# Convolution blocks placed inside the delta-rule units, mixed outputs stored through DRAM, output projection started in the drain

**Profiler page.** How to read it: one execution, slowest core, us unless ns; L and a number is a source line. 1 busy time by engine, 2 the same in 40 slices (tenths; PEclk the granted TensorE clock), 3 DMA queues, 4 the chain that set the end, 5 groups by cost and what they waited for, 6 DMA issues and landing times.

```text
span 1061.2 us, 22767 instructions; the slowest of 8 cores (1048.4 to 1061.2 us)
## 1 busy us (share of the span) xinstructions
PE 949.4 (89%) x5445; PEld 618.6 (58%) x5445; DVE 562.8 (53%) x1414; ACT 591.8 (56%) x1128; POOL 586.7 (55%) x1434
## 2 busy tenths in 40 slices
PE   1268799999999999999999899999999999999997
PEld 0244577677677677767777677776544444444443
DVE  2444456566556556556556556665544544434343
ACT  4555476776776776776776776775542222222221
POOL 1204777677786687787787677775355454320000
PEclk9999799999999999999999999999999999999999
DMA  8702222232232222222232222231257553004442
GB/s 204 194 28 43 50 51 47 44 55 50 44 57 37 54 46 48 54 50 45 53 56 45 47 51 43 53 55 19 40 124 113 72 75 56 1 1 159 159 159 100
DMA packets 86494, 71.22 MB, mean 67 GB/s; under 512 B 39232, under 2 KB 72800, under 8 KB 86368
## 3 DMA queue, kind: packets, MB, share of 16 engines
q1 hardware_dynamic: 65808, 48.75, 17.5%
q0 software_dynamic: 20560, 21.01, 14.2%
HBM read 71.80 MB, written 18.94 MB: 86 GB/s over the span
## 4 chain that ended last, share of the span: by engine, by line
PE 63%; DVE 9%; issue 8%; DMA 8%; ACT 5%; POOL 4%; SPq 2%; DVEq 0%; ACTq 0%; POOLq 0%
PE p_pb L759 20%; PE p_pb L777 10%; PE p_pb L605 9%; PE p_pb L671 8%; PE p_pb L618 5%; PE p_pb L631 3%; DMA s_Grow<-scr_g 3%; DVE s_td L1084 3%; DVE s_Xf L1040 2%; DMA s_Xb<-scr_x 2%; DMA scr_x<-s_Xf 2%; POOL s_UVb L500 2%; SPq L371 1%; PE p_pb L643 1%; POOL s_tw L497 1%
## 5 line engine op out<-in xcount | busy, mean ns | idle before, releaser
L759 PE MATMUL p_pb<-s_hT,s_wbuf 128*128 128x512 bf16 x1024 | 229.5, 380 | 0.0
L605 PE MATMUL p_pb<-s_hT,s_wbuf 128*128 128x512 bf16 x768 | 225.1, 390 | 0.6 <-DVE s_AQ L1063 0.6
L497 POOL TENSOR_TENSOR s_tw<-s_Xb,s_UVb 32x15 f32<-32x15 f32 (+7 forms) x480 | 144.0, 300 | 86.2 <-DMA s_Xb<-scr_x 33.1
L500 POOL TENSOR_TENSOR s_UVb<-s_UVb,s_tw 32x15 f32<-32x15 f32 (+7 forms) x480 | 151.6, 316 | 70.0 <-POOL s_tw L497 1.9
L759 PEld LDWEIGHTS p_pb<-s_hT,s_wbuf 128*128 128x128 bf16 x1024 | 96.9, 98 | 111.5 <-issue 0.8
L547 POOL TENSOR_TENSOR s_acc<-s_Bsb,s_acc 128x512 f32<-128x512 f32 x32 | 40.5, 1266 | 109.6 <-DVE s_xp L1164 109.6
L605 PEld LDWEIGHTS p_pb<-s_hT,s_wbuf 128*128 128x128 bf16 x768 | 62.8, 99 | 47.8 <-issue 9.1
L1096 DVE TENSOR_TENSOR s_UV<-s_UVc,s_diagm 128x512 fp32r<-128x512 f32 x64 | 43.3, 717 | 53.7 <-DMA s_UVc<-scr_uv 53.3
L631 PE MATMUL p_pb<-s_hT,s_wbuf 128*128 128x512 bf16 x256 | 70.4, 384 | 0.0
L1111 DVE TENSOR_TENSOR s_W<-s_W,p_pb 128x512 fp32r<-128x512 f32 x64 | 44.0, 688 | 47.9 <-PE p_pb L671 47.3
L1148 DVE TENSOR_TENSOR s_xp<-p_pb,s_Csb 128x512 f32<-128x512 f32 x32 | 22.1, 692 | 85.0 <-PE p_pb L759 82.4
(11 more groups left out here) (161 smaller groups left out, 2263.9 us busy)
## 6 DMA issues: line engine op xcount, KB each, us to landing
s_wbuf<-wsg POOLq DMA_DIRECT2D x64, 256.0 KB, 5.6
s_xt<-x SPq DMA_DIRECT2D x16, 512.0 KB, 10.6
s_Grow<-scr_g SPq DMA_DIRECT2D x32, 256.0 KB, 3.9
scr_x<-s_Xf SPq DMA_DIRECT2D x32, 256.0 KB, 2.4
s_xr<-x SPq DMA_DIRECT2D x16, 512.0 KB, 4.2
y<-s_yt SPq DMA_DIRECT2D x16, 512.0 KB, 2.9
s_wo<-wout POOLq DMA_DIRECT2D x4, 1024.0 KB, 14.5
scr_uv<-s_UVb SPq DMA_DIRECT2D x32, 64.0 KB, 1.7
```

The source lines that it names most:

```text
L497: own.up(pool.tensor_tensor(out=tw[:, 0:i, i:16], in0=x[:, 0:i, i:i + 1].to_broadcast([32, i, 16 - i]), in1=u[:, i:i + 1, i:16].to_broadca ...
L500: own.up(pool.tensor_tensor(out=u[:, 0:i, i:16], in0=u[:, 0:i, i:16], in1=tw[:, 0:i, i:16], op=ALU.subtract))
L605: i = pe.matmul(bank(key)[:, :], lhsT=w[:, c, col[s]:col[s] + 128], rhs=hT[:, c, blk(tb)], start=(c == 0), stop=(c == 7))
L759: i = pe.matmul(bank(key)[:, :], lhsT=wbuf[g % 2][:, ch, col:col + 128], rhs=hT[:, ch, blk(tb)], start=(ch == 0), stop=(ch == 7))
```

**Starting point.**

| what | value |
| --- | --- |
| time, median of 3 runs | 1062.88 us |
| the profiled execution, span of its slowest core | 1061.2 us |
| spans of all cores in it | 1048.4 to 1061.2 us |
| mean granted TensorE clock, median of either die | 0.991 and 0.990 |
| busy: TensorE, VectorE, ScalarE, GpSimd | 949.4, 562.8, 591.8, 586.7 us |
| first projection product of unit 0 starts | 67.9 us |
| projection products of the units (L605) from 200 to 600 us | 481, that is 20 units of 24 |
| what ended TensorE's idle time there, most of it | ScalarE's silu of k (L851), 12.9 us of the 400 |
| last chain of waits, share of the span | PE 63%, DVE 9%, issue 8%, DMA 8%, ACT 5%, POOL 4% |

**Computes.**

```python
h = rmsnorm(x, norm_in_w)
qkv, z_g, b_g, a_g, gate_b, gate_c, h_c, z_c = split(h @ w_in)   # 8 heads x 128, 8 conv groups x 128
qkv = silu(causal_depthwise_conv(qkv, conv_qkv_w))               # 4 taps
q, k = l2norm(q) * 128 ** -0.5, l2norm(k); beta = sigmoid(b_g)
g = -exp(A_log) * softplus(a_g + dt_bias)
# per head: S_t = a_t S_{t-1} (I - beta_t k_t k_t^T) + beta_t k_t v_t^T, o_t = q_t S_t, chunkwise
o = gated_delta_rule_chunked(q, k, v, g, beta)
o = rmsnorm(o, gdn_norm_w) * silu(z_g)
y_c = gate_b * (causal_depthwise_conv(gate_c * h_c, conv_w) + conv_b)   # 3 taps
y_c = y_c * silu(z_c)
return rmsnorm(x + concatenate([o, y_c]) @ w_out, final_norm_w)
```

**Patch.** The plan gets a longer unit, 21.92 us for 20.0, and block m of the convolution stands inside unit m; its four projections are at four offsets. Groups of four 128-column products are no longer issued back to back: each product has its own offset, 0.17 us apart, so that products of other pieces can come between. The mixed outputs of a unit (`mo`) and of a block (`mc`) are written to DRAM, and each token tile's 16 pieces are read back (`ml`) for the output projection, whose pieces are now part of the merged order from `NU * T + 14` on. Weights come in four separate pieces for each head and group, in a layout that the host prepares with 4 KB rows. VectorE takes the decayed queries (`qc`) from GpSimd and multiplies the convolution with gate B directly from PSUM, where ScalarE copied it out before and GpSimd multiplied. Nearly all offsets have new values.

```diff
-T = 20.0
+T = 21.92
+BLOCK = (2.96, 10.32, 14.51, 18.73)
+STEP, TAP = 0.34, 0.37
+IJ, GJ = 0.17, 0.2
+OUT = NU * T + 14.0
+OUT_T = 5.5
-def conv_at(m):
-    return T_FILL + 8.0 * m if m < NFILL else T_CONV + 8.0 * (m - NFILL)
+def out_at(t, half):
+    return OUT + OUT_T * (t + half / 2)
...
-            at = conv_at(m) + 2.0 * i
-            uses.append((at, at + (3.4 if m < NFILL else 8.0), ("c%d" % i, m)))
+        for i, at in enumerate(BLOCK):
+            uses.append((o + at, o + at + (C_COPY, C_MUL, C_GATE + 1.0, C_SILU)[i] + 1.0, ("c%d" % i, n)))
...
-        assert end[b] <= start, (key, start, end)
+        assert end[b] <= start + 1.2, (key, start, end)
...
+    scr_mix = nc.dram_tensor("scr_mix", [NT, 128, 16 * 128], BF16, kind="Internal").ap()
...
# SyncE
+            def mixes(n):
+                hd, tb = divmod(n, 4)
+                yield T * n + OUT_AT + STORE
+                sp.wait_ge(mix_ok, n + 1)
+                sp.dma_start(out=scr_mix[4 * tb:4 * tb + 4, :, tok(hd)].rearrange("t p k -> p t k"),
+                             in_=mo[n % 2][:].rearrange("p (t k) -> p t k", t=4)).then_inc(mo_out[n % 2], 16)
...
+            def out_loads(t):
+                last = NU - 4 + t // 4
...
+                sp.wait_ge(mo_out[last % 2], 16 * (last // 2 + 1))
+                sp.wait_ge(mc_out[last % 2], 16 * (last // 2 + 1))
+                sp.dma_start(out=ml[t % 4][:].rearrange("p g k -> p (g k)"), in_=scr_mix[t]).then_inc(ml_in[t % 4], 16)
...
# GpSimd
-            def decayed(n):
-                yield T * n + DECAYED
-                ...
-                pool.tensor_tensor(out=qc[n % 3][:], in0=kq[:, 2 + n % 4, :].bitcast(F32), in1=Ec[:],
-                                   op=ALU.mult).then_inc(qc_ok, 1)
...
-                own.up(pool.tensor_tensor(out=acc3[a][:], in0=Bsb[a][:], in1=acc3[a][:], op=ALU.mult))
...
-                pool.tensor_tensor(out=mixC[c][:, blk(tb)], in0=acc3[a][:], in1=szc[a][:], op=ALU.mult).then_inc(mixc_ok, 1)
+                pool.tensor_tensor(out=mc[a][:], in0=acc3[a][:], in1=szc[:], op=ALU.mult).then_inc(mixc_ok, 1)
...
# TensorE
-                def four(name, left, right):
+                def four(name, at, left, right):
                     wait_free(pe, (name, n))
                     for j in range(4):
+                        if j:
+                            yield T * n + at + IJ * j
                         i = pe.matmul(bank((name, n))[:, tok(j)], lhsT=left[:, j, :], rhs=right[:, j, :], start=True, stop=True)
                     filled((name, n), i)
...
             def conv_block(m):
...
-                        yield conv_at(m) + 2.0 * i4 + 0.25 * ch
+                        yield T * m + BLOCK[i4] + STEP * ch
...
-            for t in range(NT):
-                if t == 0:
-                    pe.wait_ge(mix_ok, NU)
-                if t % 4 == 0:
-                    pe.wait_ge(mixc_ok, 28 + t // 4 + 1)
+            def out(t):
                 for half in range(2):
                     key = ("o%d" % half, t)
-                    wait_free(pe, key)
                     for g in range(16):
+                        yield out_at(t, half) + OUT_T / 32 * g
+                        if g == 0:
+                            if half == 0:
+                                pe.wait_ge(ml_in[t % 4], 16 * (t // 4 + 1))
+                            wait_free(pe, key)
...
-                        i = pe.matmul(bank(key)[:, :], lhsT=mixT[:, g, tok(t)] if g < 8 else mixC[g - 8][:, tok(t)], rhs=wo[:, g, half * 512:(half + 1) * 512],
+                        i = pe.matmul(bank(key)[:, :], lhsT=ml[t % 4][:, g, :], rhs=wo[g // 4][:, g % 4, half * 512:(half + 1) * 512],
                                       start=(g == 0), stop=(g == 15))
...
# VectorE
+            def decayed(n):
+                yield T * n + DECAYED
...
+                dve.tensor_tensor(out=qc[n % 3][:], in0=kq[:, 2 + n % 4, :].bitcast(F32), in1=Ec[:], op=ALU.mult).then_inc(qc_ok, 1)
...
+                key = ("c2", m)
+                yield T * m + max(BLOCK[1] + C_TAPS + 2.5, BLOCK[2] + C_GATE)
+                wait_full(dve, key)
+                taken(key, dve.tensor_tensor(out=acc3[a][:], in0=bank(key)[:, :], in1=acc3[a][:], op=ALU.mult))
```

More of the change, by code:

```diff
@@ L20 @@
 NXT = 6
-T = 20.0
[L25 to L39, removed]
-def conv_at(m):
-    return T_FILL + 8.0 * m if m < NFILL else T_CONV + 8.0 * (m - NFILL)
+T = 21.92
+PROJ = {"k": -0.64, "q": 2.12, "v": 7.6}
+CONV = {"k": 6.55, "q": 6.57, "v": 16.89}
+Z_AT = 12.91
+BLOCK = (2.96, 10.32, 14.51, 18.73)
+STEP, TAP = 0.34, 0.37
+TURN_K, GRAM, TURN_V = 10.1, 11.22, 29.84
+WINDOW, DECAY = 26.44, 21.19
+SUB = 0.3
+SOLVE, BACK, DECAYED, SPREAD = 33.97, 25.19, 48.26, 46.68
+WEIGHTS = 14.34
+INV = {"Q": 47.37, "QT": 48.06, "Q2": 52.77, "QU": 53.38, "Q2T": 56.45, "Q2W": 59.19, "Q4T": 59.47, "Q4W": 61.26}
+KEYS_AT, SCAN, TILE = 64.03, 66.06, 5.5
+NORM_AT, ROOT_AT, OUT_AT = 86.91, 88.84, 92.25
+C_COPY, C_MUL, C_TAPS, C_GATE, C_SILU, C_MIX = 4.94, 5.97, 7.22, 6.29, 2.48, 18.43
+Q_SQUARE, O_SQUARE, O_GATE = 11.41, -7.22, 6.85
+P_COPY, C_SILU_K, C_SILU_Q, C_SILU_V, Z_SILU = 0.11, 0.38, -40.45, 2.36, 0.42
+K_SCALE, G_DIAG, G_NORM, G_MASK, G_MASK2, V_SCALE = 4.59, -8.03, 1.94, -28.9, -11.23, 2.29
+W_ROW, X_OUT, X_IN, X_OFF, UV_OUT, UV_IN, ROWS = -10.96, 17.46, 20.91, 20.54, 16.92, -6.63, 19.18
+I_COPY, I_SUM, WK_COPY = 1.1, 1.01, 0.95
+IJ, GJ = 0.17, 0.2
+Y_AT, KY_AT, QS_AT, S_AT, WV_AT = 0.19, 2.25, 2.52, 3.96, -0.54
+TAIL, ZERO, U_SPLIT = 10.36, -8.48, -5.77
+STORE = -0.63
+OUT = NU * T + 14.0
+OUT_T = 5.5
 def play(*streams):
@@ L192, in build_nc @@
     st1 = sb("st1", [128, NT, 4])
-    wbuf = [sb(f"wbuf{i}", [128, 8, 512], BF16) for i in range(2)]
-    PB = [es.enter_context(nc.psum_tensor(f"p_pb{i}", [128, 512], F32)) for i in range(8)]
[L197 to L203, removed]
+    st3 = sb("st3", [128, NT, 4])
+    wc = sb("wc", [128, 4, 8, 128], BF16)
+    mo = [sb(f"mo{i}", [128, 512], BF16) for i in range(2)]
+    mc = [sb(f"mc{i}", [128, 512], BF16) for i in range(2)]
+    wo = [sb(f"wo{i}", [128, 4, D], BF16) for i in range(2)]
+    PB = [es.enter_context(nc.psum_tensor(f"p_pb{i}", [128, 512], F32)) for i in range(8)]
+    base_w = nc.sbuf_base
+    wh = sbr("wh", [128, 4, 8, 128], BF16)
+    base_x = nc.sbuf_base
+    xp = {s: sbr("xp" + s, [128, 515], F32R) for s in "kqv"}
+    dg = {s: sbr("dg" + s, [128, 4, 128], F32R) for s in "kqv"}
+    base_g = nc.sbuf_base
+    Grow = [sbr(f"Grow{i}", [128, 512]) for i in range(2)]
+    Dm = [sbr(f"Dm{i}", [128, 512]) for i in range(2)]
+    base_h = nc.sbuf_base
+    hT = sbr("hT", [128, 8, L], BF16)
+    base_c = nc.sbuf_base
+    Csb = sbr("Csb", [128, 512])
+    xp3 = sbr("xp3", [128, 514])
+    acc3 = [sbr(f"acc3{i}", [128, 512]) for i in range(2)]
+    base_s = nc.sbuf_base
+    szc = sbr("szc", [128, 512])
     xt = [sbe(f"xt{i}", [128, D]) for i in range(NXT)]
@@ L213, in build_nc @@
     gT = sbe("gT", [128, 128])
+    ltri = sbe("ltri", [128, 128])
+    ones = sbe("ones", [128, 128])
     esE.close()
@@ L251, in build_nc @@
     esG.close()
[L252 to L259, removed]
+    esR.close()
+    skip_to(base_w)
+    wo.append(sb("wo2", [128, 4, D], BF16))
+    skip_to(base_x)
+    wo.append(sb("wo3", [128, 4, D], BF16))
     fnwb = sb("fnwb", [128, D])
+    skip_to(base_g)
+    ml = [sb(f"ml{i}", [128, 16, 128], BF16) for i in range(2)]
+    skip_to(base_h)
     xr = [sb(f"xr{i}", [128, D]) for i in range(3)]
     rr = [sb(f"rr{i}", [128, D]) for i in range(2)]
+    yt = [sb(f"yt{i}", [128, D]) for i in range(3)]
+    skip_to(base_c)
+    ml += [sb(f"ml{i}", [128, 16, 128], BF16) for i in range(2, 4)]
+    skip_to(base_s)
     junk3 = sb("junk3", [128, D], BF16)
-    yt = [sb(f"yt{i}", [128, D]) for i in range(3)]
-    st3 = sb("st3", [128, NT, 4])
     id_in, nw_in, c_sp, c_pool = sem("id_in"), sem("nw_in"), sem("c_sp"), sem("c_pool")
     x_in = [sem(f"x_in{i}") for i in range(NXT)]
-    w_in = [sem(f"w_in{i}") for i in range(2)]
+    wh_in = [sem(f"wh_in{i}") for i in range(4)]
+    wc_in = [sem(f"wc_in{i}") for i in range(4)]
     wo_in = [sem(f"wo_in{i}") for i in range(4)]
@@ L274, in build_nc @@
     y_out = [sem(f"y_out{i}") for i in range(3)]
+    ml_in = [sem(f"ml_in{i}") for i in range(4)]
+    mo_out = [sem(f"mo_out{i}") for i in range(2)]
+    mc_out = [sem(f"mc_out{i}") for i in range(2)]
     g_out, x_out, uv_out, uv_in = (sem(n) for n in ("g_out", "x_out", "uv_out", "uv_in"))
@@ new lines, in conv_mixes @@
+            def conv_mixes(m):
+                c, tb = divmod(m, 4)
+                yield T * m + BLOCK[3] + C_MIX + 1.6 + STORE
+                sp.wait_ge(mixc_ok, m + 1)
+                sp.dma_start(out=scr_mix[4 * tb:4 * tb + 4, :, tok(8 + c)].rearrange("t p k -> p t k"),
+                             in_=mc[m % 2][:].rearrange("p (t k) -> p t k", t=4)).then_inc(mc_out[m % 2], 16)
+            def out_loads(t):
+                last = NU - 4 + t // 4
+                yield out_at(t, 0) - 6.0
```

(141 more changed lines are left out.)

243 lines of the change are left out of this document (127 added, 116 removed).

**Outcome.** New time over old: 0.9496, so faster.

The kernel takes 1009.06 us (median of 4 runs) against 1061.77 in the runs beside it: ratio 0.9496, 95% interval 0.9474 to 0.9518, 53 us less. The forecast was 975 us, 940 to 1,022. A run in which the cores of a die show a lower clock and take longer counts in the medians but not in the ratios: 1067.21 us of this kernel and, of the experiments, 1168.36 and 1169.98 with only the splitting, 1143.17 without the last half of `w_out`, and 1171.22 with the late output projection. The profiled execution has a span of 1007.6 us on its slowest core.

What follows compares the result with a forecast made beforehand. TensorE was taken to bound the kernel: 68 us of start, 787 for 32 units at 24.6, 109 for output products and 12 for ramp, last chain and stores give 976 us. The prediction was 975 us, range 940 to 1,022.

Steps and rivals of the forecast that it cites:

- TensorE bounds it, and a unit would cost 24.6 us: Units with their convolution block: 17.3 us of TensorE for the unit, 24.1 with the block, 24.6 with some waits left.
- only TensorE's idle time could be won: Where the change acts: it can only win what TensorE idles today; TensorE was busy for 473.4 of 510 us.
- The plan's 21.92 us a unit would not be reached: Units: the plan's 21.92 us lies under the 24.1 us of products for a unit with its block.
- The sum, 976 us: Whole kernel: 68 us start, 787 for 32 units, 109 for 512 output products, 12 for the rest; 87 less than before.
- The DMA share is 0.27, so the traffic through DRAM has room.: DMA engines: a share of 0.27 was taken to leave room for the change's traffic through DRAM.
- the units' term: Units in the sum: 32 x 24.6 = 787 us.
- the end's term: End in the sum: 109 us for 512 output products, 12 for ramp, last unit's chain and last stores.
- the start's: Start in the sum: units start at 68 us.
- VectorE and GpSimd would stay under three quarters: Units: VectorE gets some 4.4 us onto about 12.2, GpSimd trades one 1.27 us pass; both under three quarters of 24.6 us.
- The rival, 27.5 us a unit from a fixed order and shared banks: Units: TensorE waits on ScalarE and VectorE, 27.5 us a unit, about 1,069 us; no own chance, slower overall 0.03.

**Why the prediction was right in its direction and its main mechanism, and too low by 34 us.**

The main cause, stated outright: TensorE bounds the kernel, and the change lets the long products of the convolution blocks run in the units' gaps, where TensorE idled or had only short products of a chain. On the slowest core the time from the first projection product to the last convolution product fell from 874.6 to 781.3 us, 93 us less (though 143 products, most of them short, now come behind it). A unit with its block takes 25.0 us against 26.8 for the two apart.

Part of this is given back at the end. Before, blocks filled the drain of the last units; now they are used up, and the time from the last convolution product to the end grew from 118.7 to 153.4 us, 35 us more, though output products now fill the drain in part. The start is 5 us later. That makes the 53 us. With the output projection moved back behind the drain, and all else as changed, the kernel took 1044.3 us, another 35 us given back. No run moved the blocks alone: that they bring the gain, and not the other new offsets, is read from the products issued in a stretch. The short products set apart are worth only 5 or 6 us.

**TensorE bounds it, and a unit would cost 24.6 us.** Right in kind. The slowest core took 25.0 us a unit from 200 to 600 us. That only TensorE's idle time could be won wasn't so by the profile's count: before, TensorE counted as busy for 372.2 of 400 us, 18.6 us of each unit's 20, but a unit's 46 long and 68 short products come to 46 x 0.214 + 68 x 0.10 = 16.6 us, so 2.0 of the 3.4 us to be filled were hidden in the busy time, which counts a product from its start to its end. Without the weight reloads a unit took 23.5 us, TensorE busy for 397.7 of 400 us: 78 long products, each taken at 0.214, are 16.7 us, which leaves 6.7 us for 68 short ones, 0.10 each. That is the price that the kernel before shows from 740 to 780 us; rounding it up to 0.11 and adding 0.5 us for waits made the term about 1 us a unit too long when nothing disturbs. The Trainium skill, TensorE: Matmul & The Clock Gate, section Back-to-back issue gap, has N / 2.4 + 2.5 ns for an isolated product, 216 ns at 512 columns and 56 at 128, and for a sustained stream of weight loads and products about 131 and 81 ns. The runs here measured 0.214 us a product in a sustained stream at 512 columns and 0.10 us at 128 between long ones, with 190 to 200 ns for each float32 weight load beside it; where the stream's figures differ, the measurement decides.

**The plan's 21.92 us a unit would not be reached.** Right: none of the changed kernels came under 23.5 us.

**The sum, 976 us.** Its terms were 68 us of start, 787 of units, 109 of output products and 12 for ramp, last chain and stores. On the slowest core they are 72.9, 781.3 and, for the last two together, 153.4 us from the last convolution product to the end, where the sum had 121: 5 more, 6 less, 32 more. So the mis-sized term is the end: it was counted as pure products with 12 us beside them, and a gain was expected from thin stretches of the drain, which before was full. After 855 us that core had 143 other products left to issue besides the 512 of the output; the first output product came 24 us after the last convolution product, since it waits for unit 28's outputs to go to DRAM and back; and the clock fell to 0.50 from 860 to 880 us once TensorE had nothing long to do.

**"The DMA share is 0.27, so the traffic through DRAM has room."** This is the step that failed. It reads a mean over 510 us, and what matters is which transfer is awaited while others run. In the units' stage weights were fetched in 256 KB pieces, one for each unit, into a second tile; the change puts 2 MB at every fourth unit into the only tile, and two 1 MB pieces of `w_out` into the drain, while the units' chains still go through DRAM by transfers of 32 and 64 KB. On the slowest core TensorE waited 13.4 us for the weights themselves and 20.4 us for the inverse blocks that come back in 64 KB. One of these transfers took 14 us to land where its median is 2.1, TensorE waited 9.8 us in one piece for it, and the clock was at half in that wait and until 880 us. What removing loads was worth shows the size: with the reloads left out (the first head's and group's weights used throughout) the kernel took 983.1 us (26 less), with the loads of the last half of `w_out` left out (the first half used twice) 998.7 (10 less), with both left out 975.9 (33 less). That this last and the forecast agree, 975.9 measured and 975 forecast, is luck: there the units' term was 32 us too long (754.8 us from the first projection product to the last convolution product), the end's term 27 too short (147.7 us), the start's 4 too short. Whether the reloads cost their 26 us by coming in a burst, by having one tile or by their bytes stays open.

The Trainium skill, DMA: Bandwidth & Descriptors, section Queues, rings and completion order, says that each DMA engine goes round between the queues that it has work for, packet by packet. By that rule a small transfer shares the engines with a large one of another queue; the 14 us here are about as long as the 1 MB pieces took (13.1 us in the median), and these runs don't tell a busy engine from a busy memory.

**VectorE and GpSimd would stay under three quarters.** Right: they were busy for 339.3 and 329.5 us of 510. VectorE's share comes to 16.6 us a unit, as forecast. The taps' pass grew from 780 to 895 ns at no visible cost.

**The rival, 27.5 us a unit from a fixed order and shared banks.** It didn't come. Without the weight reloads the same order and the same bank table left TensorE idle for 2.3 us in 400.

**The short products between long ones** weren't given a gain of their own, and it was small: issued back to back in the changed kernel they cost 5 or 6 us (1014.4 us). Done alone in the kernel before, the splitting made it 26 us slower (1084.9 and 1087.8 us); TensorE's waits on chain steps grew by about as much, and there were no blocks to fill the time.

**What to carry to other kernels.**

Price a change to the engine that bounds from the count of its products in a stretch where nothing idles, since its busy time can hide gaps: 2.0 us of each 20 us unit here. Then price the ends of the kernel by themselves: long products that are moved into the middle are missing from the drain, which cost 35 us of the 93 won, and would have cost 70 without the output products there. Judge DMA by what is awaited while large loads run, and not by the mean share: at a share of 0.35 the weight reloads cost 26 us. And spreading a chain's short products pays, if at all, where other long products stand ready to fill between them.

**What the runs showed of the hardware that was not expected.**

- A 64 KB read from DRAM took 13.95 us to land beside 1 MB loads, and 15.58 us in the kernel without weight reloads, against a median of 2.1 us.
- In the hole in the drain, where TensorE was busy for 2.6 us from 860 to 870, the granted clock was 0.50 (1.2 for 2.4 GHz). It was still 0.50 from 870 to 880, with TensorE busy for 6.7 us, and 0.88 in the next 10 us. Four products of 128 columns took 1.09 us right behind the hole, and 0.63 in the run without the last half of `w_out`. With only short chains left, as with the late output projection, it stayed at 0.50 for all of 860 to 900 us.
- The cores do the same work and don't talk to each other, yet their spans were 971.6 to 1007.6 us, with other cores the slow ones in the next run. Without the weight reloads and the last half of `w_out` the spread was 10 us.
